# Paged caches staged in device memory during the attention, and the mLSTM's products grouped by form

**Profiler page.** The page is one execution under the profiler, slowest core; times in us unless marked ns, Lnnn a source line. Parts: engine busy times, 40 slices in busy tenths (PEclk is TensorE's granted clock), DMA queues, the critical chain, the costliest instruction groups (busy, mean ns, idle before and its releaser), DMA issues.

```text
span 2045.2 us, 28485 instructions
## 1 busy us (share of the span) xinstructions
PE 1960.5 (96%) x11273; PEld 1548.0 (76%) x11273; DVE 811.3 (40%) x1529; ACT 520.3 (25%) x947; POOL 372.9 (18%) x440
## 2 busy tenths in 40 slices
PE   6999999989999999898899999999999999999998
PEld 3588877775666665555566777999999999888876
DVE  2444334475656566631312268221112111335344
ACT  2322201133444444311201155211111111223232
POOL 0000111222222223223000142000000000255553
PEclk8999999999999999999999999999999999999999
DMA  9352000023000000365434355111111111235453
GB/s 363 131 175 104 22 22 22 22 64 110 12 11 11 12 11 12 87 179 162 120 87 130 117 182 176 43 42 53 51 42 42 53 51 42 103 124 176 143 186 114
DMA packets 172077, 184.38 MB, mean 90 GB/s; under 512 B 9925, under 2 KB 142253, under 8 KB 171502
## 3 DMA queue, kind: packets, MB, share of 16 engines
q1 hardware_dynamic: 171950, 182.60, 28.4%
HBM read 170.23 MB, written 16.53 MB: 91 GB/s over the span
## 4 chain that ended last, share of the span: by engine, by line
PE 82%; SPq 7%; DVE 3%; issue 3%; ACT 2%; DMA 2%; POOL 1%; ACTq 0%; POOLq 0%; DVEq 0%
PE ps L2776 24%; PE ps L2264 9%; PE ps L2678 6%; PE ps L2531 5%; PE ps L2285 5%; PE ps L2719 5%; PE ps L2721 5%; PE ps L2720 5%; PE ps L2482 3%; PE ps L2521 3%; PE ps L2499 3%; SPq L800 1%; SPq L804 1%; SPq L802 1%; DMA arena<-in_w_ada 1%
## 5 line engine op out<-in xcount | busy, mean ns | idle before, releaser
L2776 PE MATMUL ps<-h_hi,wup_hi 128*128 128x344 f32 x1008 | 322.5, 320 | 2.7 <-DVE arena L2114 2.7
L2776 PE MATMUL ps<-h_lo,wup_hi 128*128 128x344 f32 x1008 | 323.1, 321 | 0.0
L2776 PE MATMUL ps<-h_hi,wup_lo 128*128 128x344 f32 x1008 | 322.5, 320 | 0.0
L1086 POOL CAST ra_hi<-arena 128x384 fp32r<-128x384 f32 (+1 forms) x90 | 49.8, 554 | 820.2 <-PE ps L2776 453.1
L2264 PE MATMUL ps<-arena,hT 128*128 128x261 f32 (+2 forms) x768 | 194.2, 407 | 3.4 <-ACT hT L1141 2.5
L2719 PE MATMUL ps<-rw_hi,ra_hi 128*128 128x512 f32 x480 | 190.4, 397 | 5.1 <-DVE rw_lo L1962 5.1
L2776 PEld LDWEIGHTS ps<-h_hi,wup_hi 128*128 128x128 f32 x1008 | 189.5, 188 | 3.2 <-issue 1.8
L2776 PEld LDWEIGHTS ps<-h_lo,wup_hi 128*128 128x128 f32 x1008 | 189.6, 188 | 0.0
L2776 PEld LDWEIGHTS ps<-h_hi,wup_lo 128*128 128x128 f32 x1008 | 189.4, 188 | 0.0
L2721 PE MATMUL ps<-rw_lo,ra_hi 128*128 128x512 f32 x480 | 189.3, 394 | 0.0
L2720 PE MATMUL ps<-rw_hi,ra_lo 128*128 128x512 f32 x480 | 188.3, 392 | 0.0
(11 more groups left out here) (434 smaller groups left out, 2825.5 us busy)
## 6 DMA issues: line engine op xcount, KB each, us to landing
hT<-in_w_down SPq DMA_DIRECT2D x65, 512.0 KB, 3.3
arena<-in_w_ada SPq DMA_DIRECT2D x12, 2048.0 KB, 7.8
arena<-in_w_up SPq DMA_DIRECT2D x42, 512.0 KB, 4.6
arena<-in_w_out SPq DMA_DIRECT2D x24, 512.0 KB, 3.9
arena<-in_w_in SPq DMA_DIRECT2D x17, 512.0 KB, 4.5
arena<-in_cache_cmp_kv SPq DMA_DIRECT2D x64, 128.0 KB, 2.1
arena<-in_cache_slc_kv SPq DMA_DIRECT2D x128, 64.0 KB, 1.9
arena<-in_w_in SPq DMA_DIRECT2D x4, 1544.0 KB, 12.9
```

Of the source, the lines that this page charges most:

```text
L2776: ins = nc.tensor.matmul(ps[:, bank, 0:TG], w(place, k0 + k), h[:, k, toks], start=(k == 0 and j == 0), stop=(k == KD - 1 and j == 2))
```

**Starting point.**

| | us |
|---|---|
| median of 3 runs | 2049.81 |
| lowest, highest | 2043.48, 2050.96 |
| time of the profiled execution | 2047.03 |
| span of the profiled execution | 2045.2 |
| PE busy | 1960.5 (96%) |
| DVE, ACT, POOL busy | 811.3, 520.3, 372.9 |
| chain that ended last, PE | 82% |
| chain that ended last, SPq (SyncE's queue) | 7% |

**Computes.**

```python
def nsa_sample(parts, pos, cache_cmp, cache_slc, cache_win, page_table, w_cmp_k, w_cmp_v):
    q, gates, k_c, v_c, k_s, v_s, k_w, v_w = nsa_inputs(parts, pos)
    cmp_past = cache_cmp[page_table].reshape(B, past_len, 2, N_KV, HEAD_DIM)
    slc_past = cache_slc[page_table].reshape(B, past_len, 2, N_KV, HEAD_DIM)
    kc = compress(jnp.concatenate([cmp_past[:, :, 0], k_c], axis=1), w_cmp_k)
    vc = compress(jnp.concatenate([cmp_past[:, :, 1], v_c], axis=1), w_cmp_v)
    k_blk = to_blocks(jnp.concatenate([slc_past[:, :, 0], k_s], axis=1))
    v_blk = to_blocks(jnp.concatenate([slc_past[:, :, 1], v_s], axis=1))
    ...

def layer(...):
    ...
    merged = jax.nn.sigmoid(parts['ga']) * (y_a @ w_proj_a) + jax.nn.sigmoid(parts['gb']) * (y_b @ w_proj_b)

# mLSTM, one chunk: the two products that add up to num
num = jnp.einsum('bhts,bhsv->bhtv', w, vb) + a_inter[..., None] * jnp.einsum('bhtd,bhdv->bhtv', qb, C)
```

**Change tried.** Two tensors in device memory are added. Beneath the attention, ahead of the gate loads 2 to 5, SyncE copies the pages of all 8 samples into them, page by page, in the order of the samples. In the merge each sample's keys are then two loads (and the window's), its values one (and the window's). The counts on the semaphores follow. Ahead of the first key load SyncE waits for all 128 copies. In the mLSTM's `m_back` the four products with `wgt` come first and then the four with `qeT`. Two heads share one bank, and the flag `start` is set on the first product of a bank alone.

```diff
+        past_cmp, past_slc = (nc.dram_tensor(f"past_{n}", [NS, NPAGE, PAGE, 2 * NKV * HD], F32, kind="Internal").ap() for n in ("cmp", "slc"))
...
         def keys_landed(b):
-            return s_ldk[b % 2], 272 * (b // 2 + 1)
+            return s_ldk[b % 2], 48 * (b // 2 + 1)
...
+            def stage_pages(b):
+
+                for j in range(NPAGE):
+                    page = sp.value_load(ptab[0:1, b * NPAGE + j:b * NPAGE + j + 1], min_val=0,
+                                         max_val=t["cache_cmp_kv"].shape[1] - 1)
+                    for dst, src in ((past_cmp, t["cache_cmp_kv"]), (past_slc, t["cache_slc_kv"])):
+                        sp.dma_start(dst[b, j:j + 1], src[0, bass.ds(page, 1)].rearrange("o p a g d -> o p (a g d)")).then_inc(s_newwin, 16)
+
+            sp.wait_ge(s_const, 64)
             for m in range(2, MF):
+                if m < 6:
+                    stage_pages(2 * m - 4)
+                    stage_pages(2 * m - 3)
                 load_gate(m)
...
             def load_keys(b):
...
-                for j in range(NPAGE):
-                    page = sp.value_load(ptab[0:1, b * NPAGE + j:b * NPAGE + j + 1], min_val=0,
-                                         max_val=t["cache_cmp_kv"].shape[1] - 1)
-                    sp.dma_start(pg_cmp[s][:, j:j + 1, :],
-                                 t["cache_cmp_kv"][0, bass.ds(page, 1)].rearrange("o p a g d -> p o (a g d)")).then_inc(s_ldk[s], 16)
-                    sp.dma_start(pg_slc[s][:, j:j + 1, :],
-                                 t["cache_slc_kv"][0, bass.ds(page, 1), :, 0].rearrange("o p g d -> p o (g d)")).then_inc(s_ldk[s], 16)
+                sp.dma_start(pg_cmp[s], past_cmp[b].rearrange("j p c -> p j c")).then_inc(s_ldk[s], 16)
+                sp.dma_start(pg_slc[s], past_slc[b, :, :, 0:NKV * HD].rearrange("j p c -> p j c")).then_inc(s_ldk[s], 16)
                 sp.dma_start(pg_win[s], win_rows(b, 0)).then_inc(s_ldk[s], 16)
...
             def load_values(b):
...
-                for j in range(NPAGE):
-                    page = sp.value_load(ptab[0:1, b * NPAGE + j:b * NPAGE + j + 1], min_val=0,
-                                         max_val=t["cache_slc_kv"].shape[1] - 1)
-                    sp.dma_start(pv_slc[v][:, j:j + 1, :],
-                                 t["cache_slc_kv"][0, bass.ds(page, 1), :, 1].rearrange("o p g d -> p o (g d)")).then_inc(s_vld[v], 16)
+                sp.dma_start(pv_slc[v], past_slc[b, :, :, NKV * HD:2 * NKV * HD].rearrange("j p c -> p j c")).then_inc(s_vld[v], 16)
                 sp.dma_start(pv_win[v], win_rows(b, 1)).then_inc(s_vld[v], 16)
...
+            sp.wait_ge(s_newwin, 16 * (1 + 2 * NS * NPAGE))
             load_keys(0)
...
                 for h in range(MH):
-                    out = ps[:, 5 + h // 2, (h % 2) * (DV + 1):(h % 2 + 1) * (DV + 1)]
-                    nc.tensor.matmul(out, wgt[s][:, h, :], vone[s][:, h, :], start=True, stop=False)
-                    nc.tensor.matmul(out, qeT[s][:, h, :], Cst[:, h, :], start=False, stop=True)
+                    nc.tensor.matmul(out[h], wgt[s][:, h, :], vone[s][:, h, :], start=(h % 2 == 0), stop=False, skip_group_check=True)
+                for h in range(MH):
+                    nc.tensor.matmul(out[h], qeT[s][:, h, :], Cst[:, h, :], start=False, stop=(h % 2 == 1), skip_group_check=True)
```

More of the change, by code:

```diff
@@ L560, in keys_landed @@
         def keys_landed(b):
-            return s_ldk[b % 2], 272 * (b // 2 + 1)
+            return s_ldk[b % 2], 48 * (b // 2 + 1)
         def values_landed(b):
-            return s_vld[b % 4], (1088 if b % 2 == 0 else 0) + 144 * (b // 4 + 1)
+            return s_vld[b % 4], (192 if b % 2 == 0 else 0) + 32 * (b // 4 + 1)
         s_rw = [sem(f"rows_w{j}") for j in range(4)]
@@ L786, in _ @@
             give(sgt, flat_rows(scr["g"], 3))
+            def stage_pages(b):
[5 more added lines that the diff above has]
+            sp.wait_ge(s_const, 64)
             for m in range(2, MF):
+                if m < 6:
+                    stage_pages(2 * m - 4)
+                    stage_pages(2 * m - 3)
                 load_gate(m)
-            sp.wait_ge(s_const, 64)
             def win_rows(b, a):
@@ L869, in _ @@
                 load_values(b)
-            sp.wait_ge(s_newwin, 16)
             sp.wait_ge(s_rows, 16 * 10)
@@ L1059, in _ @@
                 for s in range(2):
-                    pool.wait_ge(s_ldk[s], i * 272 + 272)
+                    pool.wait_ge(s_ldk[s], i * 48 + 48)
                     for a, w in ((0, wck), (1, wcv)):
@@ L2386, in m_back @@
                 pe.wait_ge(s_C, c + 1)
+                out = [ps[:, 5 + h // 2, (h % 2) * (DV + 1):(h % 2 + 1) * (DV + 1)] for h in range(MH)]
                 for h in range(MH):
-                    out = ps[:, 5 + h // 2, (h % 2) * (DV + 1):(h % 2 + 1) * (DV + 1)]
-                    nc.tensor.matmul(out, wgt[s][:, h, :], vone[s][:, h, :], start=True, stop=False)
-                    nc.tensor.matmul(out, qeT[s][:, h, :], Cst[:, h, :], start=False, stop=True)
+                    nc.tensor.matmul(out[h], wgt[s][:, h, :], vone[s][:, h, :], start=(h % 2 == 0), stop=False, skip_group_check=True)
+                for h in range(MH):
+                    nc.tensor.matmul(out[h], qeT[s][:, h, :], Cst[:, h, :], start=False, stop=(h % 2 == 1), skip_group_check=True)
                 for h in range(MH):
```

**Predicted.** PE was taken to bound the kernel, with SyncE's queue pacing it in the merge. Merge 21 - 3 + 5 = 23 us, mLSTM 0 to 1, copies about 0: 2049.8 less 24 gives 2026 us, range 2015 to 2041.

**Effect.** Run time went down by 1.3%.

The changed kernel takes 2018.93 us (median of 4 runs, 2018.33 to 2025.37), the kernel before, in the same measurement, 2047.48 us (4 runs, 2043.48 to 2050.96). The ratio is 0.9868, with a 95% interval of 0.9839 to 0.9897. The gain is 28.5 us.

The account below looks back on a forecast made before the run.

Parts of the forecast that it names:

- the term for the mLSTM's products: mLSTM: products cost 313 and 323 ns in either order, with no idle time ahead; at most 2 us gained, 0 to 1 taken.
- SyncE's queue set the pace in the merge: Merge: SyncE issues 192 page loads one after another; PE waits 11.4 us for keys and 6.3 us for first weights.
- 23 us would come from the merge: Merge: gain of 21 us idle time, less 3 us of remaining waits, plus 5 us of clock, 23 us.
- The 21 us of idle time: Merge, 840 to 1020 us: PE's idle time adds up to 21 us, most of it in four windows.
- about 5 us of lower clock: Merge: in two windows the granted clock is 0.83 where neighbours have 1.00, costing about 5 us together.
- The 3 us left for remaining waits: Merge: 3 us of waits stay, for the first keys and between engines.
- the copies cost nothing beneath the attention: Attention: 128 copies go out while SyncE would wait and DMA queues are nearly empty; cost about 0.
- The case of 40 us lost to slow copies: Attention: slow copies delay gate weights or finish late, losing 40 us, about 2065 us; chance of slower by over 0.5%: 0.06.

**Why the prediction was right, and where it was not.**

The main cause of the gain is that SyncE's queue no longer sets the pace in the merge: 20.8 of the 28.5 us came with the staging of the pages alone. The forecast of 2026 us, with 2015 to 2041 as its range, held the measured 2018.93 us. The direction and the place in the merge were right; the term for the mLSTM's products was not.

**That SyncE's queue set the pace in the merge was right, and it is the main cause.** The staging alone took the kernel from 2049.71 to 2028.93 us. Before, SyncE worked without a single wait from 848.0 us, when it issued the mLSTM state's load, to 1007.1, when it came to the weights that PE needs after the samples' first values: 159 us. These weights landed at 1015.2, and PE reached them 166.9 us after the merge's start. Where nothing held it up, in the kernel that loads the staged pages one by one, PE needed 144.1 us to the same place (the merge took 284.5 us there, against 308.7). The 24.2 us between the two merges are 17.7 us of PE's waits for keys and weights, and some 6.5 us that fit a lower clock behind such waits: from 1015.2 to 1021.6 us the granted clock was 0.76, and a chain of 16 products took 6.39 us instead of 4.89.

Of a page's 1.57 us on SyncE, 0.95 are its two issues; the rest is the read of the page number into a register and the addresses worked out from it. With 192 loads kept but no page number read, the kernel took 2014.89 us. With the number read again, but the addresses fixed, the merge took 291.7 us instead of 284.5, and SyncE needed 144.0 us to the same weights. Hence it isn't the number of loads: the time is won by taking register work off the queue, enough to bring it below PE's time. The prediction had counted both, the page numbers and the 192 issues, and did not tell them apart.

The Trainium skill, "DMA: Bandwidth & Descriptors", section "Issuing engines are not separate DMA queues", calls the time to initiate a DMA on the sequencer "usually small relative to the DMA itself". For a single load the trace agrees: 0.34 us for its issue, and 2.1 us until it lands. But the loads overlap one another and the issues don't, so 192 of them with their register work came to more than PE's time.

**That 23 us would come from the merge was near: with the staging alone it was 20.8 us in the medians, and the merge became 17.6 us shorter between the two profiles.** The 21 us of idle time and about 5 us of lower clock were a good bound (with single loads, where no new wait came up, the merge became 24.2 us shorter). The 3 us left for remaining waits were too few: with whole loads the merge is 6.6 us longer than with single ones. In the merge's second unit PE waits 4.4 us for VectorE. Behind this idle time the granted clock was 0.50 from 868.5 to 872.0 us, the lower of its two levels (1.2 and 2.4 GHz), and the work up to the next chain but one took 10.7 us instead of 8.5. VectorE is late because four of its operations take 6.8 us longer in all, and in the traces all four run beside an operation of GpSimd on the keys that have just landed. With single loads GpSimd starts at another moment, and the same four keep their lengths.

**That the copies cost nothing beneath the attention was right.** From its first product with the values to its last the attention took 371.2 us before and 372.3 after; with no copies and the mLSTM's new order alone it was also 372.3, and when the changed kernel ran once more it was 369.4. The case of 40 us lost to slow copies didn't occur.

**The step that failed is the mLSTM's products: "at most 2 us come from it, I take 0 to 1".** With nothing but their order changed the kernel took 2041.86 us for 2049.71, 7.8 us less. The forecast took the mean durations (313 and 323 ns), with no idle time ahead, to be the same in either order. But matmuls overlap: inside a run of one form, records with a median duration of 275 ns start 0.11 us apart. A duration doesn't show how soon the next one starts. From start to start, a product (a pair of records) took 0.42 us where the stationary operand changed between 128 and 64 rows ahead of it and behind it, and 0.22 us within a run of the same form. With 7, 4 and 1 changes inside a chunk's block it took 3.24, 2.66 and 2.07 us: 0.195 us for a change. The order with 4 changes keeps all four pairs of products that add into the same place one right after the other, as in the 3.24 us, and is faster all the same; so it is the form and not the accumulation. Six changes fewer in 8 chunks make 9.4 us; some 2 us were lost again behind the mLSTM, where the granted clock was 0.78 instead of 0.88 over about 30 us, in every trace with the new order. The Trainium skill, "TensorEngine Tiling (Array Packing)", section "Key Properties", says that changing the tiling mode drains the TensorE. The traces agree in that a change between such forms costs time, 0.195 us each; the drain itself can't be seen in them.

So the forecast's 24 us were made up of 23 and 1, and the measured 28.5 of 20.8 and 7.8. The two errors have opposite signs and partly cancel, which is luck; the products' term missed by nearly 7 us. Some 2 us more lie between forecast and result because the kernel before took 2047.48 us in the final measurement, and the forecast started from 2049.8.

**What stays open.** That the pages' place in memory has no part was not tried alone. A load landed after 2.1 us from the scattered pages, and after 2.0 and 2.5 us from the copies in two kernels, of which the one with 2.5 us was the fastest; and SyncE's own time to the weights fell from 159.1 to 144.0 us once the addresses were fixed, which is nearly the 17.0 us by which the merge became shorter. That GpSimd's operation makes VectorE's longer is read from the traces, and no run moved it. Why the clock behind the mLSTM falls to 0.78 with the new order is open. Single loads beat whole ones by about 4 us in the medians (ratios of 0.983 and 0.9857 to the kernel before, each on its own chip), and their intervals overlap.

**What to carry to other kernels.**

Add up what a queue has to do between two points that the compute must pass, register reads and address arithmetic with it, and compare the sum with the compute's own time there. What is saved counts down to the compute's time and no further. Data that land earlier also start other engines earlier: look at what these then run beside. For TensorE, take the time from start to start and not the mean duration, and look for products of unlike form in turn: grouping them by form was worth 0.2 us for each change saved here, and what it saves did not show as idle time in the profile.

**What the runs showed of the hardware.**

- A change of the stationary operand's form (128 or 64 rows with 128 columns) costs PE 0.195 us, with records of 129 columns that otherwise start 0.11 us apart.
- A page number read into a register takes SyncE 0.271 us for the load and 0.152 us for the register operations behind it. A page with this read and two issues takes 1.40 us, without the read 0.95 us, and with addresses worked out from the register 1.57 us.
- With the same work and nearly the same waits, but another order of products ahead of it, a stretch of about 30 us behind the mLSTM had a granted clock of 0.78 instead of 0.88, in five traces against three.
- An operation of VectorE over 128x1024 elements with two inputs in SBUF took 1.22 to 1.29 us, and 3.37 us where GpSimd ran one of the same form at the same time. In other places the VectorE operation kept its 1.22 to 1.28 us, and GpSimd's took 2.8 to 3.3 us instead of 2.35.
